# Order of square sums, chunk transposes and weight loads in a two-mixer transformer block

**Profiler page.** One profiled execution on the slowest core, in us unless ns is written; L12 is line 12 of the kernel. 1 busy time (PEld: TensorE's weight loads), 2 busy tenths in 40 slices (PEclk: granted clock), 3 DMA queues, 4 the chain that ended last, 5 costly groups with the idle time before them and its releaser, 6 DMA issues.

```text
span 1372.2 us, 19827 instructions; the slowest of 8 cores (1364.4 to 1372.2 us)
## 1 busy us (share of the span) xinstructions
PE 1170.3 (85%) x6759; PEld 570.2 (42%) x6874; DVE 563.6 (41%) x767; ACT 483.1 (35%) x870; POOL 301.1 (22%) x285
## 2 busy tenths in 40 slices
PE   1889997768998789976665699999999999998886
PEld 1435554334554444432222344444444444443332
DVE  2444025551025652046666355433322333335555
ACT  3536434445335545366774123411111101112221
POOL 9401035550126652115545000000000000000000
PEclk9999999999999999988887899999999999999998
DMA  9414200000211117400000921350250062001111
GB/s 175 122 62 48 32 1 1 1 1 1 32 17 17 17 17 130 102 1 0 0 1 2 227 86 62 60 95 1 31 85 1 0 91 48 1 0 62 62 62 62
DMA packets 44816, 62.29 MB, mean 45 GB/s; under 512 B 9632, under 2 KB 34208, under 8 KB 44720
## 3 DMA queue, kind: packets, MB, share of 16 engines
q0 software_dynamic: 33072, 28.87, 15.3%
q1 hardware_dynamic: 11648, 32.14, 6.9%
HBM read 81.49 MB, written 8.39 MB: 66 GB/s over the span
## 4 chain that ended last, share of the span: by engine, by line
PE 77%; issue 7%; ACT 7%; DVE 5%; DMA 3%; POOL 0%; DVEq 0%; ACTq 0%; SPq 0%; POOLq 0%
PE P L1010 11%; PE P L1018 11%; PE P L1034 11%; PE P L873 4%; PE P L944 4%; PE P L754 4%; PE P L953 4%; PE P L630 4%; PE P L623 4%; PE P L710 3%; PE P L726 3%; PE P L906 2%; DMA arena<-w_in 2%; PE P L755 2%; PE P L915 2%
## 5 line engine op out<-in xcount | busy, mean ns | idle before, releaser
L1034 PE MATMUL P<-arena 128*128 128x512 bf16 x689 | 164.6, 393 | 17.7 <-DVE arena L1342 16.2
L1588 ACT ACTIVATE arena<-P 128x512 f32<-128x512 f32 x88 | 52.2, 597 | 334.7 <-PE P L1010 334.7
L1010 PE MATMUL P<-arena 128*128 128x512 bf16 x691 | 165.3, 379 | 0.7
L1018 PE MATMUL P<-arena 128*128 128x512 bf16 x690 | 164.9, 379 | 0.7
L1334 DVE TENSOR_TENSOR arena<-arena,P 128x512 bf16<-128x512 f32 x88 | 60.2, 687 | 226.4 <-PE P L1018 223.4
L1034 PEld LDWEIGHTS P<-arena 128*128 128x128 bf16 x704 | 66.8, 100 | 113.2 <-issue 51.8
L1342 DVE TENSOR_TENSOR arena<-arena,P 128x512 f32<-128x512 f32 x128 | 87.0, 686 | 54.9 <-PE P L1034 54.9
L1018 PEld LDWEIGHTS P<-arena 128*128 128x128 bf16 x704 | 68.9, 98 | 83.1
L1010 PEld LDWEIGHTS P<-arena 128*128 128x128 bf16 x704 | 68.6, 98 | 82.6 <-issue 0.4
L601 POOL DMA_DIRECT2D arena<-w_gate x4 | 3.7, 921 | 350.7 <-PE P L1034 225.2
L623 PE MATMUL P<-arena 128*128 128x512 bf16 (+1 forms) x234 | 51.8, 376 | 26.8 <-DMA arena<-w_in 18.5
(11 more groups left out here) (197 smaller groups left out, 1813.9 us busy)
## 6 DMA issues: line engine op xcount, KB each, us to landing
arena<-x SPq DMA_DIRECT2D x32, 512.0 KB, 3.9
out<-arena SPq DMA_DIRECT2D x16, 512.0 KB, 2.6
arena<-w_in POOLq DMA_DIRECT2D x12, 512.0 KB, 6.7
arena<-w_out SPq DMA_DIRECT2D x8, 512.0 KB, 6.8
arena<-w_gate POOLq DMA_DIRECT2D x2, 1536.0 KB, 15.3
arena<-w_up POOLq DMA_DIRECT2D x2, 1536.0 KB, 24.2
arena<-w_down POOLq DMA_DIRECT2D x2, 1536.0 KB, 31.1
arena<-w_gate POOLq DMA_DIRECT2D x2, 1280.0 KB, 15.9
```

Of the source, the lines that this page charges most:

```text
L1010: mm = pe.matmul(P[bg][:, :], lhsT=wgs[sl][:, kc, f * 128:(f + 1) * 128], rhs=u2T[:, kc, tg * 512:(tg + 1) * 512], start=kc == 0, stop=kc ...
L1018: mm = pe.matmul(P[bu][:, :], lhsT=wus[sl][:, kc, f * 128:(f + 1) * 128], rhs=u2T[:, kc, tg * 512:(tg + 1) * 512], start=kc == 0, stop=kc ...
L1034: mm = pe.matmul(P[4 + dh][:, :], lhsT=hb[:, f, j * 128:(j + 1) * 128], rhs=wds[sl][:, f, dh * 512:(dh + 1) * 512], start=f == 0, stop=f = ...
```

**Starting point.**

| what | value |
|---|---|
| median of 3 runs | 1373.94 us (1373.88 to 1398.13) |
| the profiled execution's own time | 1373.73 us |
| its span (slowest core; all 1364.4 to 1372.2) | 1372.2 us |
| TensorE busy | 1170.3 us, 85% |
| VectorE, ScalarE, GpSimd busy | 563.6, 483.1, 301.1 us |
| chain that ended last | TensorE 77%, issue 7%, ScalarE 7%, VectorE 5%, DMA 3% |

**Task.**

```python
u = rmsnorm(h, norm1_w);  proj = u @ w_in
z, xbc, dt_raw, g_lru, x_lru = jnp.split(proj, IN_SPLITS, axis=-1)
# ssd_mixer: conv + silu, then per chunk of 128 tokens and group
y_diag = einsum('bclsgj,bcsgjp->bclgjp', cb[..., None] * lmat, xdt)
states = einsum('bclgn,bclgjp->bcgjpn', b_c, xdt * decay_states[..., None])
_, prev = lax.scan(step, h0, (states, chunk_decay))          # h * d + s, chunk by chunk
y_off  = einsum('bclgn,bcgjpn->bclgjp', c_c, prev) * exp(cs)[..., None]
y_ssd  = rmsnorm((y_diag + y_off + xs * d_skip) * silu(z), norm_w)      # per group
# rglru_mixer: conv, then
r = sigmoid(blockdiag(xr, wa) + ba);  i = sigmoid(blockdiag(xr, wx) + bx)
log_a = -LRU_C * r * softplus(-lam);  a = exp(log_a)
u = sqrt(-expm1(2 * log_a)) * (i * xr);  h = scan(h -> a * h + u)
y_lru = rmsnorm(gelu(gate) * h, norm_w)
h = h + concat([y_ssd, y_lru]) @ w_out
u = rmsnorm(h, norm2_w);  h = h + (silu(u @ w_gate) * (u @ w_up)) @ w_down
out = rmsnorm(h, final_norm_w)
```

**Patch.**

- In the chunk loop the transposes of the previous chunk are issued right behind the second segment sum, ahead of the state product, the off-diagonal product and the second filler list. ScalarE's copy of them moves up in the same way, ahead of the chunk norm.
- In group 0, chunks with one filler have it in the second list instead of the first.
- The square sums of a recurrent tile are issued one tile later (behind the gates of tile k come the sums of tile k - 4 instead of k - 3).
- The first feed-forward weights wait until six half tiles of the residual have been added; VectorE waits for the second norm's weights where it first uses them instead of ahead of the first residual add.

```diff
@@ -361,7 +361,7 @@
                 m += a + b
             return lists
 
-        FILL = [spread([(1, 1)] + [(1, 1 if k in (2, 4, 6, 8, 10, 12, 14, 15) else 0) for k in range(1, 16)]),
+        FILL = [spread([(1, 1)] + [(1 if k in (2, 4, 6, 8, 10, 12, 14, 15) else 0, 1) for k in range(1, 16)]),
                 spread([(2, 1) if k % 4 == 0 else (1, 1) for k in range(16)])]
         assert FILL[0][15][1][-1] == N1 - 1 and FILL[1][15][1][-1] == NL - 1
 
@@ -593,7 +593,9 @@
                 f0, nf = groups[q]
                 sl = q % 2
                 if q == 0:
+
                     pool.wait_ge(s_yl, 16)
+                    pool.wait_ge(s_hs, 6)
                 elif q == 1:
                     pool.wait_ge(s_olmm, 32)
                 else:
@@ -850,13 +852,14 @@
                         fill(m)
                     if k + 1 <= 16:
                         segments(g, k + 1, 1)
+                    if k >= 2:
+                        gn_transposes(g, k - 1)
+                    if k + 1 <= 16:
                         if k + 1 <= 15:
                             states(g, k + 1)
                         y_off(g, k + 1)
                     for m in lists[1]:
                         fill(m)
-                    if k >= 2:
-                        gn_transposes(g, k - 1)
                     if k + 2 <= 16:
                         scores(g, k + 2)
 
@@ -962,8 +965,8 @@
                 if k + 1 < 16:
                     lru_conv(k + 1)
                 lru_gates(k)
-                if k >= 3:
-                    lru_sums(k - 3)
+                if k >= 4:
+                    lru_sums(k - 4)
 
 
             def n2_transposes(t):
@@ -974,6 +977,7 @@
                     mt = pe.transpose(out=Pb[6 + t % 2][:, kc * 128:(kc + 1) * 128], in_=ub2[t % 2][:, kc * 128:(kc + 1) * 128], identity=ident_bf[:, :])
                 mt.then_inc(s_tp2, 1)
 
+            lru_sums(12)
             out_ssd(0)
             lru_sums(13)
             out_ssd(1)
@@ -1286,6 +1290,8 @@
 
 
             def apply2(t):
+                if t == 0:
+                    dve.wait_ge(s_nw2, 16)
                 dve.wait_ge(s_rs2, t + 1)
                 if t >= 2:
                     dve.wait_ge(s_tp2, t - 1)
@@ -1307,7 +1313,6 @@
                 dve.scalar_tensor_tensor(out=hsl, in0=P[(slot % 3) * 2 + 1][:, :], scalar=rstd_l[:, i:i + 1], in1=hsl, op0=ALU.mult,
                                          op1=ALU.add).then_inc(s_hl1, 1)
 
-            dve.wait_ge(s_nw2, 16)
             dve.wait_ge(s_rsl, 1)
             ssd_add(0)
             for slot in range(32):
@@ -1508,14 +1513,14 @@
                         fill_copy(g, m)
                     if k + 1 <= 16:
                         decays(g, k + 1, 1)
+                    if k >= 2:
+                        yt_copy(g, k - 1)
                     if k >= 1:
                         chunk_rstd(g, k)
                     if k + 1 <= 15:
                         prev_copy(g, k + 1)
                     for m in lists[1]:
                         fill_copy(g, m)
-                    if k >= 2:
-                        yt_copy(g, k - 1)
 
 
             for m, (cc, gi) in enumerate(GU):
```

**Outcome.** Change in run time: -5.5%.

The changed kernel takes 1298.61 us (median; 1297.33 to 1300.34) against 1373.94 us before: the ratio is 0.9453, 95% interval 0.943 to 0.9475, so it is 5.5% faster. (Some executions of the kernel before show a lower clock on the cores of one die and take longer; the times and ratios here leave them out.) On the same core (3) in both profiles TensorE's busy time fell by 9.7 us (1175.1 to 1165.4 us) while the span fell by 70.7 us (1368.1 to 1297.4 us): most of what went is time in which TensorE stood idle.

The account below looks back on a forecast made before the run. The prediction took TensorE as the engine everything ends on, idle for named reasons. Its terms, 38 + 6 + 9 = 53 us, led from 1374 to about 1321 us, 8 times in 10 between 1298 and 1348 us.

Parts of the forecast that it names:

- the mixer's term: First mixer's chunk loop: nearly all of the diagonal products' 41.7 us wait for ScalarE's copy goes; 38 us counted.
- a part handed back: Chunk loop, chunks with one filler: the earlier transposes wait some 0.7 us for VectorE's norm.
- a little more: Chunk loop: shorter pauses speed up matmuls; eight after a long pause took 3.15 us, about half that without one.
- The recurrence: Recurrent stage: hardly any of the square sums' 48.1 us can be had; 0.8 us a pair, about 6 us for eight.
- The first output tile: First output tile: VectorE idle 14.45 us for norm weights, TensorE 10.5 us behind it; turning both orders gives 9 us.
- The way to a slower kernel: Chunk loop: transposes wait up to 1.8 us in all 32 chunks, old wait left; about 1417 us; slower by over 2% 0.03.

**Why the prediction was right, and its largest term too small.**

**The main cause.** Most of the 75 us is the wait of TensorE's diagonal products for ScalarE's copy of the transposed chunk, 41.7 us in 28 chunks before and none after. Moving the transposes ahead of the states and the copy ahead of the chunk norm, with nothing else changed, took the kernel to 1324.7 us, from 1376.62 us measured beside it (ratio 0.9624). The prediction named this wait and its cause, and they held. It takes both halves: the earlier transposes on TensorE alone left the two chunk loops at 128.6 and 122.0 us (128.1 and 122.0 us before), because ScalarE still came to the copy 2.6 us after the transposes had ended, behind the norm and the state copy. The earlier copy alone gave 27 us: the wait fell from 41.7 to 19.7 us (core 3) and vanished only in group 0's chunks without a second filler, where the transposes come early anyway. Both gave 50 us.

The Trainium skill, page "PSUM — Partial Sum Buffer", section "Engine vs sequencer instructions", says that ScalarE's queue is strict FIFO. The trace agrees: with the transposes moved alone they ended at 249.38 us, and the copy, for which the trace shows no other wait, started at 251.98 us, right behind the norm and the state copy, which stand ahead of it in ScalarE's order.

**The size of the mixer's term.** The prediction put the mixer at 38 us; it gave 57.7 us (34.3 in group 0, 23.4 in group 1). It took nearly all of the 41.7 us wait, less a part handed back (transposes that wait for VectorE's norm), and "a little more" for matmuls that run faster when the pauses are shorter. Two things were mis-sized, and together they make up about the 20 us:

- The score product's wait for the decayed weights, 7.4 us in 7 chunks of group 0, stood in the waits of the kernel before and was not counted. The filler's new place removed it: with only the fillers moved (and the square sums, which act in another stage), group 0's loop fell by 13.7 us, although the wait for the copy stayed at 21.2 us there.
- TensorE's own work got faster by more than "a little". On one core the instructions of the two loops took 13.7 us less of it: 87.44 us instead of 97.24 us in group 0, whose granted clock rose from 0.91 to 0.96, and 96.38 us instead of 100.23 us in group 1. That the pauses lowered the clock in group 0 was shown by filling them: with 70 matmuls whose result nobody reads put into the wait of that loop, the clock rose to 0.97 and the loop fell by 6.3 us, more work in less time. In group 1 the clock was 0.99 already, and the same filling gave nothing.

The part handed back was sized rightly: six chunks with one filler wait 0.76 us each for the norm (0.7 us was said), and over both loops the waits for it grew from 3.4 to 8.2 us.

On one core the account closes: 44.3 us less waiting and 13.7 us less busy time make the 58.0 us. Not all of the 13.7 us is shown to be clock: the fillers' wide products took 5.8 us less in group 0 (52.4 to 46.6 us) and 1.6 us less in group 1 (62.1 to 60.5 us); where the rest comes from, no run tells.

**The recurrence.** The prediction said that of the 48.1 us for which the square sums waited hardly any could be had, since the convolution behind them needs the input scaling, which VectorE runs just ahead of the square. It put this at 6 us; the stage gave 9.1 us, and 8.6 us with the sums moved and nothing else changed in that stage. The wait did move: the convolution now waits 33.8 us for the scaling in 8 places, where it waited 8.4 us in 2. Two waits of the square sums, 13.2 us, remain, one at the end of the stage and one behind the first output product.

**The first output tile.** The prediction gave 9 us to the two turned orders there, because VectorE waited for norm weights that loaded beside the feed-forward weights; the stretch from the first output product to the feed-forward gave 8.8 us. Neither order does it alone: with VectorE's wait for the norm weights moved alone 3.1 us (one execution), with the feed-forward weights held back alone 5.4 us. What the prediction left out is that the residual tile comes late too. With the wait for the norm weights moved alone, VectorE stood idle 10.27 us for that tile instead, which was loaded at the same time as the feed-forward weights. With those held back, the residual tiles of this stretch landed in 6.1 us instead of 9.1 us (median, core 3) and the norm weights in 6.1 us instead of 11.7 us. Even in the changed kernel VectorE stands idle 9.64 us there for the residual tile, where it stood 15.73 us for the norm weights before (both core 3); the tile's load is issued at 683.1 us, and VectorE has had nothing to do since 679.8 us:

```profile
763.25 1.29 DVE L1300 TENSOR_TENSOR arena<-arena,P 128x512 f32<-128x512 f32 x2 [15.73 <-DMA arena<-norm_w]
689.41 1.29 DVE L1306 TENSOR_TENSOR arena<-arena,P 128x512 f32<-128x512 f32 x2 [9.64 <-DMA arena<-x]
```

The held-back weights cost nothing later (feed-forward 493.4 us before, 493.8 us after).

**The way to a slower kernel** that the prediction named, transposes waiting for the norm in all 32 chunks with the old wait left, did not come: they wait in 9 places, 9.1 us in all, and the old wait is gone.

The range of 1298 to 1348 us held the 1298.61 us by 0.6 us only, and that was luck: the likeliest time of 1321 us was 22 us too high, of which the mixer's term makes 20 us and the recurrence's 3 us.

**What to carry to other kernels.**

A handoff across two engines (produce, then copy out) is early only if it is early in both instruction streams: moving it in one gave 0 or 27 us, in both 50 us. When a list of waits is summed for one stage, count all of its rows, the small ones too, and look at the granted clock of that stage: in the loop at 0.91 taking pauses away gave back more than their length, in the loop at 0.99 filling them gave nothing. A large wait is worth only the time until the next thing that the same work needs; the square sums waited 48.1 us, and moving them made the recurrence 9.1 us shorter.

**What the runs showed of the hardware.**

In group 0's loop of the kernel before, TensorE stood idle twice in close succession in six chunks, 1.03 us and 1.75 us, with one short product (L763, 0.22 us) between. Two of the six on core 0:

```profile
233.48 0.22 PE L763 MATMUL P<-arena 128*128 128x128 bf16 x1 [1.03 <-DVE arena L1126]
...
235.44 0.19 PE L803 MATMUL P<-arena 128*128 128x64 bf16 x1 [1.75 <-ACT arena L1471]
...
236.57 1.89 PE L710 MATMUL P<-arena 128*128 128x512 bf16 x8
...
248.63 0.22 PE L763 MATMUL P<-arena 128*128 128x128 bf16 x1 [1.03 <-DVE arena L1126]
...
250.59 0.19 PE L803 MATMUL P<-arena 128*128 128x64 bf16 x1 [1.75 <-ACT arena L1471]
```

Behind the second pair the granted clock was 0.50 (251.4 to 254.6 us), the lower of its two levels, and eight 128x512 matmuls took 3.15 us; behind the first it was 1.00, and the same eight took 1.89 us. Of the six pairs the clock fell behind four and stayed at 1.00 behind two, so pauses of this length lowered it often and not always; what made the difference, no run tells. Matmuls that compute nothing of use, put in the longer pause, brought the clock of the whole loop from 0.91 to 0.97.
